# Causal depthwise convolution on block-diagonal weights, inverse roots as powers on GpSimd, and rows 4 to 15 of x loaded from one queue

### Which function is being tuned?

```python
hn = rmsnorm(x, norm_mix_g)                      # mean of squares per token, rsqrt
za, zg, zu, zv = split(hn @ w_in + b_in, 4)      # 512 channels each
a = za * sigmoid(zg)                             # GLU
a = causal_depthwise_conv(a, conv_w) + conv_b    # 31 taps, each channel by itself
conv_out = silu(layernorm(a))
v = layernorm(gelu(zv))                          # rsqrt of the variance per token
gm_out = gelu(zu) * (W_s v + b_s)                # causal mixing inside chunks of 128 tokens
h = x + concat(conv_out, gm_out) @ w_out
h = h + cross_attention(rmsnorm(h), rmsnorm(mem))
h = h + swiglu(rmsnorm(h))
y = rmsnorm(h)
```

### Which lines change?

The gathered windows go. The Toeplitz weights are spread onto a block-diagonal 128x128 matrix (four 32x32 blocks, so four spreads for each channel group and not two), and two accumulating matmuls for each r read aTT itself, own block and block before. ScalarE does 6 of the 16 spreads and VectorE 10 (before, 4 and 4). The convolution of group 0 stands ahead of the last gate of the GLU, group 1 behind the GLU, groups 2 and 3 behind u(0); the transposes back and the biases move with them. The inverse roots of rows 4 to 15, of the halo and of v's variance become two GpSimd instructions each, an addition and a power. The squares of rows 4 to 7 stand between the first sigmoids, and TensorE transposes rows 4 to 7 behind the first tile's last gate. Rows 4 to 7 of x no longer come from SyncE's queue but from GpSimd's, behind the GLU's weights.

```diff
 # SyncE
-    rows(4)
-    rows(5)
-    sp.wait_ge(k.ld_win["q1"], 16)
-    rows(6)
-    rows(7)
-    windows(sp, k, 0, "first")
...
-    windows(sp, k, 0, "third")
-    windows(sp, k, 0, "last")
 # GpSimd
+    def inverse_root(out, mean, eps, *key):
+        np_, n = out.shape[0], out.shape[1]
+        i = pool.tensor_scalar(out=k.safe_t[0:np_, 0:n], in0=mean, scalar1=eps, scalar2=None, op0=ALU.add)
+        i.then_inc(k.safe.sem, k.safe.hit(*key))
+        pool.wait_ge(k.safe.sem, k.safe.count(*key))
+        return pool.tensor_tensor(out=out, in0=k.safe_t[0:np_, 0:n], in1=k.power_t[0:np_, 0:n], op=ALU.pow)
+
+    def finish1(lo, hi):
+        pool.wait_ge(k.stat.sem, k.stat.count(0, hi - 1))
+        i = inverse_root(k.rstd_t[:, 0, lo:hi], k.stat_t[:, 0, lo:hi], RMS_EPS, "rows", hi)
+        i.then_inc(k.prstd.sem, k.prstd.hit(hi))
+        pool.wait_ge(k.prstd.sem, k.prstd.count(hi))
...
-    for g in range(8, 12):
+    for g in range(4, 12):
         rows(g)
...
+    for g in range(4, 8):
+        finish1(g, g + 1)
...
+    finish1(8, 10)
+    finish1(10, 12)
...
+    finish1(12, 14)
+    finish1(14, 16)
 # TensorE
+    def conv(ch):
+        four = k.r1.take4("C", ch)
...
+        pe.wait_ge(k.tbda.sem, k.tbda.count(ch, 1 if ch < 2 else 0))
+        pe.wait_ge(k.tbd.sem, k.tbd.count(ch, 3))
+        pe.wait_ge(k.aT.sem, k.aT.count(NT1 - 1, ch))
+        for r in range(32):
+            b, n = four[r // 8]
+            for own in range(2):
+                i = pe.matmul(b.half[:, r * 64:(r + 1) * 64], lhsT=k.tbd_t[ch][:, r, own, :],
+                              rhs=k.aTT[:, ch, own:own + 64, r], start=(own == 0), stop=(own == 1))
...
         for c in range(3 if t == 0 else 0, 4):
+            if t == 3 and c == 3:
+                pe.wait_ge(k.aT.sem, k.aT.count("halo"))
+                conv(0)
             glu_gate(t, c)
             if t == 0:
-                A1(1, 2)
+                A1(1, 0)
             glu_value(t, c)
             if t == 0:
-                A1(1, 3)
+                for s in range(1, 4):
+                    A1(1, s)
...
+    conv_made(0)
+    conv(1)
+    pe.wait_ge(k.ld_win["uv0"], 16)
+    pe.wait_ge(k.ld_win["uv1"], 16)
+    v(0)
+    conv_made(1)
     u(0)
+    conv(2)
+    conv(3)
+    conv_made(2)
     v(1)
+    conv_made(3)
     mix(0)
 # ScalarE
-    square1(4)
-    square1(5)
-    finish(0, 4, 6)
-    square1(6)
-    finish(0, 6, 7)
-    square1(7)
-    finish(0, 7, 8)
     act.wait_ge(k.ld_vec, 16)
     for c in range(4):
         sigmoid(0, c)
+        if c < 2:
+            square1(4 + c)
+        elif c == 2:
+            square1(6)
+            square1(7)
     for g in range(8, 12):
         square1(g)
...
-    finish(0, 8, 12)
-    finish_h(0, 1, "halo", 32)
 # VectorE
+    glu(0, 0)
     scaled1(4)
+    glu(0, 1)
     scaled1(5)
     transposed1(4)
+    glu(0, 2)
+    scaled1(6)
     transposed1(5)
-    dve.wait_ge(k.ld_vec, 16)
-    scaled1(6)
     scaled1(7)
-    glu(0, 0)
     transposed1(6)
-    glu(0, 1)
     transposed1(7)
-    glu(0, 2)
     glu(0, 3)
...
+    expand(2, 1)
+    conv_rows(1)
     v_rows(0)
+    expand(3, 1)
     v_normal(0)
+    conv_rows(2)
+    conv_rows(3)
     v_rows(1)
```

More of the change, by code:

```diff
@@ L146, in declare @@
     k.bv_d = din("bv", [512])
-    k.vec_d = din("vec", [128, 40])
+    k.vec_d = din("vec", [128, 48])
     k.tz_d = din("tz", [128, 4, 32, 2, 32])
@@ L164, in declare @@
     k.ld_tz = [load("tz%d" % i) for i in range(3)]
-    k.ld_win01 = [load("windows_of_three_tiles_%d" % g) for g in range(2)]
-    k.ld_win2 = [[load("windows%d_%d" % (i, g)) for g in range(2)] for i in range(4)]
     k.ld_wout = load("wout")
@@ L189, in declare @@
     k.idb, k.one = flag("identity"), flag("a_one")
-    k.tbda = flag("third_toeplitz_spread")
+    k.tbda = flag("toeplitz_spread_by_act")
     k.stat, k.lnr, k.rstd = flag("sum_of_squares"), flag("log_mean_square"), flag("rstd_ready")
@@ L196, in declare @@
     k.gv, k.bn, k.mv = flag("gelu_v"), flag("v_partial_moments"), flag("v_moments")
-    k.lnv, k.rsv, k.vh = flag("v_log_variance"), flag("v_rstd"), flag("v_normal")
+    k.rsv, k.vh = flag("v_rstd"), flag("v_normal")
+    k.safe, k.power = flag("eps_added"), flag("power_made")
     k.lmean, k.lln, k.lrstd = flag("ln_mean"), flag("ln_log_variance"), flag("ln_rstd")
@@ L204, in declare @@
     k.half = flag("half_mean_square")
+    k.hrstd = flag("halo_rstd")
+    k.prstd = flag("rstd_by_pool")
     halves = [nc.alloc_psum_tensor("ps%s" % n, [128, 2048], F32) for n in "AB"]
@@ L221, in declare @@
     k.ones_b = tile("ones_b", p + 256, [128, 128], BF16)
-    k.vec = tile("vec", p + 512, [128, 40], F32)
+    k.vec = tile("vec", p + 512, [128, 48], F32)
+    p += 32
     k.stat_t = tile("stat", p + 672, [128, 4, NSUB], F32)
@@ L228, in declare @@
     k.mv_t = [tile("mv%d" % i, p + 1696 + 32 * i, [128, 4, 2], F32) for i in range(2)]
-    k.lnv_t = [tile("lnv%d" % i, p + 1760 + 32 * i, [128, 4], F32) for i in range(2)]
+    k.safe_t = tile("mean_and_eps", p + 1760, [128, 4], F32)
+    k.power_t = tile("power", p + 1792, [128, 4], F32)
     k.rsv_t = [tile("rsv%d" % i, p + 1824 + 32 * i, [128, 4], F32) for i in range(2)]
@@ L240, in declare @@
     k.tc = tile("tc", R3, [128, 2, 32, 2, 32], BF16)
-    k.tbd_t = [tile("tbd%d" % i, at, [128, 32, 2, 64], BF16) for i, at in enumerate((R4, R4 + 8 * KB, R6))]
+    k.tbd_t = [tile("tbd%d" % i, at, [128, 32, 2, 128], BF16) for i, at in enumerate((R4 + 16 * KB, R4, R2))]
     k.tbd_t.append(k.tbd_t[0])
-    k.win = [tile("win%d" % i, at, [128, 2, 2, 64, 32], BF16) for i, at in enumerate((R4 + 16 * KB, R2))]
     k.xhalo = tile("xhalo", R4 + 8 * KB, [128, D], F32)
@@ L273, in declare @@
     k.ah_t = tile("ah", R6 + 20 * KB + 768, [128, 4, 32], BF16)
-    k.ytmp = [tile("ytmp%d" % i, R6 + 10 * KB + 2 * KB * i, [128, 512], F32) for i in range(2)]
+    k.ytmp = [tile("ytmp%d" % i, (R6 + 6 * KB if i < 2 else R4 - 4 * KB) + 2 * KB * i, [128, 512], F32) for i in range(4)]
     k.gz = [tile("gz%d" % i, R6 + 6 * KB + 2 * KB * i, [128, 512], F32) for i in range(2)]
@@ L327, in declare @@
     return k
[L330 to L365, removed]
 def sync_program(sp, k):
@@ L490, in pool_program, with rstd_v @@
     w_in_v = k.w_in_d.rearrange("(k p) n -> p k n", p=128)
+    def inverse_root(out, mean, eps, *key):
[9 more added lines that the diff above has]
+        pool.wait_ge(k.prstd.sem, k.prstd.count(hi))
+    def rstd_v(t):
+        pool.wait_ge(k.mv.sem, k.mv.count(t, 3))
+        if t >= 2:
+            pool.wait_ge(k.vh.sem, k.vh.count(t - 2, 3))
+        i = inverse_root(k.rsv_t[t % 2][:], k.mv_t[t % 2][:, :, 1], LN_EPS, "v", t)
+        i.then_inc(k.rsv.sem, k.rsv.hit(t))
+        pool.wait_ge(k.rsv.sem, k.rsv.count(t))
     def rows(g):
@@ L510, in pool_program @@
     pool.memset(k.ones_b[:], 1.0).then_inc(k.ones.sem, k.ones.hit())
+    pool.memset(k.power_t[:], -0.5).then_inc(k.power.sem, k.power.hit())
+    pool.wait_ge(k.power.sem, k.power.count())
+    for g in range(4, 8):
+        finish1(g, g + 1)
     for g in range(4, 8):
@@ L515, in pool_program @@
     pool.dma_start(out=k.w_uv[:, 0:4, :], in_=w_in_v[:, 0:4, 1024:2048]).then_inc(k.ld_win["uv0"], 16)
-    pool.wait_ge(k.rstd.sem, k.rstd.count("halo"))
+    finish1(8, 10)
+    finish1(10, 12)
+    pool.wait_ge(k.stat.sem, k.stat.count("halo"))
+    i = inverse_root(k.stath[0:32, 8:9], k.stath[0:32, 0:1], RMS_EPS, "halo")
+    i.then_inc(k.hrstd.sem, k.hrstd.hit())
+    pool.wait_ge(k.hrstd.sem, k.hrstd.count())
     pool.wait_ge(k.hs.sem, k.hs.count(0, 0))
@@ L526, in pool_program @@
     i.then_inc(k.hsx.sem, k.hsx.hit("gained"))
[L527 to L533, removed]
+    finish1(12, 14)
+    finish1(14, 16)
     for i in range(4):
         pool.wait_ge(k.tr_x[i], 16)
+    pool.wait_ge(k.tbda.sem, k.tbda.count(0, 1))
+    pool.wait_ge(k.tbd.sem, k.tbd.count(0, 3))
+    pool.dma_start(out=k.tc[:, 0], in_=k.tz_d[:, 2]).then_inc(k.ld_tz[1], 16)
     pool.dma_start(out=k.w_uv[:, 4:8, :], in_=w_in_v[:, 4:8, 1024:2048]).then_inc(k.ld_win["uv1"], 16)
[L537 to L542, removed]
+    pool.wait_ge(k.tbda.sem, k.tbda.count(1, 1))
+    pool.wait_ge(k.tbd.sem, k.tbd.count(1, 3))
+    pool.dma_start(out=k.tc[:, 1], in_=k.tz_d[:, 3]).then_inc(k.ld_tz[2], 16)
+    rstd_v(0)
+    pool.wait_ge(k.y.sem, k.y.count(3, NT1 - 1))
     pool.dma_start(out=k.w_out[:], in_=k.w_out_d.rearrange("(k p) n -> p k n", p=128)).then_inc(k.ld_wout, 16)
@@ L566, in pool_program @@
     conv_squares(1)
+    rstd_v(1)
     mixed(0)
+    rstd_v(2)
     mixed(1)
@@ L575, in pool_program @@
         i.then_inc(k.subp.sem, k.subp.hit(c))
+    rstd_v(3)
     conv_squares(2)
@@ L649, in glu_first @@
     def glu_first():
-        early = [k.r1.take("A1", 4 + s) for s in range(2)]
         six = []
@@ L659, in glu_first @@
         for q in range(8):
[L660 to L664, removed]
             if q % 2 == 0:
@@ L694, in halo @@
             i.then_inc(b.full, 1)
+    def conv(ch):
```

(134 more changed lines are left out.)

### Where does the old version spend its time?

How to read it: one execution, slowest core, us unless ns; L and a number is a source line. 1 busy time by engine, 2 the same in 40 slices (tenths; PEclk the granted TensorE clock), 3 DMA queues, 4 the chain that set the end, 5 groups by cost and what they waited for, 6 DMA issues and landing times.

```text
span 848.4 us, 12720 instructions; the slowest of 8 cores (840.2 to 848.4 us)
## 1 busy us (share of the span) xinstructions
PE 809.8 (95%) x4248; PEld 388.0 (46%) x4248; DVE 439.5 (52%) x676; ACT 300.5 (35%) x582; POOL 85.2 (10%) x102
## 2 busy tenths in 40 slices
PE   3887999999999999999999999999999999999996
PEld 2443564444466444434444444444444444444443
DVE  4577376788746766766533332333323323325447
ACT  3465366577963444442111111111111111134544
POOL 5031242562000000000100000000010000000000
PEclk9989899999999999999999999999999999999999
DMA  8998653009793799459780009400095000002114
GB/s 184 282 197 130 143 104 59 1 11 187 138 173 40 113 128 139 79 116 149 114 136 0 2 0 136 89 1 1 0 132 92 1 1 1 0 2 100 50 75 173
DMA packets 82431, 73.79 MB, mean 87 GB/s; under 512 B 56832, under 2 KB 65680, under 8 KB 82240
## 3 DMA queue, kind: packets, MB, share of 16 engines
q0 software_dynamic: 21360, 41.36, 29.9%
q1 hardware_dynamic: 61008, 31.62, 16.9%
HBM read 81.09 MB, written 8.39 MB: 105 GB/s over the span
## 4 chain that ended last, share of the span: by engine, by line
PE 87%; DMA 4%; issue 3%; DVE 3%; ACT 2%; POOL 0%; SPq 0%; DVEq 0%; ACTq 0%; POOLq 0%
PE psB L618 41%; PE psA L618 40%; DMA sb_h<-x 2%; DMA sb_hnT<-sb_hs1w 1%; PE psA L669 1%; PE psA L869 1%; PE psB L869 1%; DMA sb_win<-sb_aTT 1%; ACT sb_junk L991 1%; DVE sb_hs1w L1368 1%; PE psA L766 0%; PE psB L766 0%; PE psA L896 0%; PE psB L669 0%; PE psB L630 0%
## 5 line engine op out<-in xcount | busy, mean ns | idle before, releaser
L1580 DVE TENSOR_TENSOR sb_h<-psB,sb_h 128x512 f32<-128x512 f32 x111 | 75.6, 689 | 63.9 <-PE psB L618 63.9
L991 ACT ACTIVATE sb_junk<-sb_h 128x1024 bf16<-128x1024 f32 x63 | 66.5, 1055 | 74.1 <-DVE sb_h L1580 53.6
L1713 DVE TENSOR_TENSOR sb_hmid<-psA,sb_sg 128x512 bf16<-128x512 f32 x45 | 31.1, 691 | 114.8 <-PE psA L618 105.1
L1265 ACT ACTIVATE sb_sg<-psB 128x512 f32<-128x512 f32 x44 | 26.3, 597 | 175.2 <-PE psB L618 171.2
L1265 ACT ACTIVATE sb_sg<-psA 128x512 f32<-128x512 f32 x44 | 26.2, 597 | 169.5 <-PE psA L618 169.4
L618 PE MATMUL psB<-sb_wd,sb_hmid 128*128 128x512 bf16 x358 | 85.4, 379 | 0.0
L618 PE MATMUL psA<-sb_hnT,sb_wg 128*128 128x512 bf16 x352 | 83.1, 379 | 2.0 <-DMA sb_hnT<-sb_hs 2.0
L618 PE MATMUL psA<-sb_hnT,sb_wu 128*128 128x512 bf16 x360 | 85.0, 379 | 0.0
L618 PE MATMUL psA<-sb_wd,sb_hmid 128*128 128x512 bf16 x346 | 82.8, 379 | 1.4 <-DVE sb_hmid L1713 1.4
L1713 DVE TENSOR_TENSOR sb_hmid<-psB,sb_sg 128x512 bf16<-128x512 f32 x43 | 29.7, 691 | 104.4 <-PE psB L618 101.2
L618 PE MATMUL psB<-sb_hnT,sb_wg 128*128 128x512 bf16 x352 | 83.2, 379 | 0.0
(11 more groups left out here) (200 smaller groups left out, 965.9 us busy)
## 6 DMA issues: line engine op xcount, KB each, us to landing
out<-sb_yb SPq DMA_DIRECT2D x15, 512.0 KB, 2.7
sb_h<-x SPq DMA_DIRECT2D x8, 512.0 KB, 12.1
sb_h<-x POOLq DMA_DIRECT2D x8, 512.0 KB, 34.7
sb_wg<-ffn_w_gate_up POOLq DMA_DIRECT2D x2, 1536.0 KB, 15.5
sb_wu<-ffn_w_gate_up POOLq DMA_DIRECT2D x2, 1536.0 KB, 24.4
sb_wd<-ffn_w_down POOLq DMA_DIRECT2D x2, 1536.0 KB, 31.2
sb_w_glu<-w_in POOLq DMA_DIRECT2D x4, 512.0 KB, 20.9
sb_w_uv<-w_in POOLq DMA_DIRECT2D x2, 1024.0 KB, 16.3
```

Source lines behind the costliest of these rows:

```text
L991: i = act.activation(out=junk[:], in_=k.h[:, g, :], func=AF.Square, accum_out=k.stat_t[:, si, g:g + 1])
L1265: act.activation(out=k.sgb[m % 2][:], in_=b.f32(), func=AF.Silu).then_inc(b.out, 1)
L1580: i = dve.tensor_tensor(out=k.h[:, g, hf * 512:(hf + 1) * 512], in0=b.f32(), in1=k.h[:, g, hf * 512:(hf + 1) * 512], op=ALU.add)
L1713: dve.tensor_tensor(out=k.hmid[i % 2][:, c, :], in0=b.f32(), in1=k.sgb[m % 2][:], op=ALU.mult).then_inc(b.out, 1)
```

### How long did it take before?

| What | Before |
|---|---|
| time, median of 3 runs | 847.19 us (847.0 to 847.77) |
| span of the profiled execution, slowest core | 848.4 us |
| spans of the eight cores | 840.2 to 848.4 us |
| TensorE matmuls busy | 809.8 us, 95% |
| VectorE busy | 439.5 us, 52% |
| ScalarE busy | 300.5 us, 35% |
| GpSimd busy | 85.2 us, 10% |
| TensorE busy from 0 to 60 us | 39.61 us |
| TensorE busy from 60 to 120 us | 54.52 us |
| TensorE busy from 120 to 200 us | 78.18 us |

### What did the forecast say?

TensorE was taken to bound the kernel, busy 95% of the span, so gains could come only before 120 us. 7.0 + 0.9 - 2.5 gave about 5 us won: 842 us, range 836 to 849.

### Faster or slower?

Run time went up by 3.1%.

The changed kernel took 874.04 us (median of 4 runs, 873.74 to 875.69), against 847.19 us before (median of 3 runs, 847.00 to 847.77; a fourth, left out, took 885.65): a ratio of 1.0311 with a 95% interval of 1.0292 to 1.0331. It is slower by 26.9 us, and the forecast was 842 us.

The account below looks back on a forecast made before the run.

Parts of the forecast that it names:

- the convolution stays at 64 matmuls a group, about 3.8 us: Convolution on TensorE: the count of 64 matmuls a group and the time of about 3.8 us a group would not change.
- the 0.9 us that TensorE had waited for the gathers: TensorE's waits at the convolution, 0.26 us and 0.6 us more before the next group, were counted as 0.9 us won.
- The term for what lies behind: Behind 120 us: VectorE's six more spreads and twelve moved transposes about cancel 1.8 us of TensorE idle up to 200 us.
- the wait for the transposed rows 12 to 15: Before 120 us: without gathers sharing the DMA queue, TensorE's 4.61 us wait and slow matmuls behind go, 7.0 us won.
- the first tile: VectorE's scalings, products and copies in series take 12.5 us; second tile starts near 48.5 us, not 42.59 us.
- The net loss: First tile: the later second tile, less the old row 8 stall that largely goes, costs an estimated 2.5 us.
- TensorE's stall for row 8: In the second tile: about 3 us, then 16 matmuls in 6.20 us; largely goes as ScalarE sheds two table loads.
- The named way to the other side: VectorE holds up TensorE's banks between u(0) and mix(0), late second tile costs 6 us: 851 us; slower at all: 0.17.

### Why was the prediction wrong?

The forecast was 842 us (836 to 849) with a gain of 5 us; the kernel took 874.04 us, 26.9 us more than before.

**The step that failed: "the convolution stays at 64 matmuls a group, about 3.8 us".** A group takes 7.24 us, four of them 29.0 us and not 15.1 us. The count of matmuls was kept, but not what ran at the same time. Before, the two matmuls of a pair had 64 weight columns each and used the two halves of the array side by side; after, own block and block before are two full-width matmuls that follow each other. Either way a matmul reads 64 columns that lie 64 bytes apart, and takes about 113 ns for it. With both matmuls of a pair of the kernel before put on the same half of the array, a group went from 3.78 to 7.21 us; with adjacent columns in the kernel after, it went from 7.24 to 2.03 us. That is the main cause of the outcome: with the convolution cut to the own block, at 3.7 us a group, the cores' median span fell by 15.1 us, from 870.6 to 855.5 us, of the 26.6 us that it had grown by. The Trainium skill, page "TensorEngine Tiling (Array Packing)", section "Key Properties", says that different tiles of the array can load weights and multiply in parallel. The traces agree: 118 ns for a pair on two halves, 226 ns on one. The Trainium skill, page "SBUF — State Buffer", section "Door 1: The DMA port swizzle", says that reads which go to a new line of 16 bytes each time pay a penalty. The measured groups agree, with the full cost from 16 bytes on (7.60 us, against 2.03 us for adjacent columns). The same page of the Trainium skill counts distances of up to 8 bfloat16 elements as free. Here 4 elements already took 4.06 us, and the measurement decides.

Two things in the profile of before could have warned. The mixing's 32 matmuls, with weights of the same 128x64 on the two halves in turn and 128 adjacent columns, took 1.08 us, 34 ns each; a convolution matmul with half the columns took 59 ns, so something else set its time. And the weights' shape, 128*64 beside 128*128, said that half the array was free for a neighbour.

**What hung on it and was not in the sum: the clock behind the convolution.** The granted clock falls from 1.00 to 0.50 within a group of these slow matmuls. The convolution does not feel it (110 and 111 ns from start to start), but 15 matmuls of the GLU behind it took 5.49 us, and 3.40 us where the convolution read adjacent columns; 31 of v(0) and of v(1) took 7.68 and 8.55 us, and 31 of u(1), at the full clock, 6.85 us. That is 2.1 + 0.8 + 1.7, about 4.6 us. With the 13.9 us of the convolution itself, less the 0.9 us that TensorE had waited for the gathers (0.26 and 0.6 us ahead of the groups), which went as forecast, it comes to the 17.6 us, in the median of the cores, that were lost between the last GLU tile and u(1).

**The term for what lies behind was mis-sized, and its cause was another engine.** The forecast let VectorE's six more spreads and twelve transposes cancel against 1.8 us of TensorE's idle time, so that nothing was lost there. From u(1) through the first projections the cores lost 7.5 us, and TensorE's two waits there lead back to GpSimd's queue, not to VectorE's spreads and transposes: the roots of v stand in its queue in order, and the root of the last tile waits for v's last moments, with 4.04 us of squares and the product for the mixing behind it. TensorE's wait ahead of the projection grew from 1.82 to 4.89 us, and the matmuls behind it ran at a granted clock of 0.50 (199.7 to 204.0 us), with four in 1.87 us where four took 1.02 us before. With the squares put ahead of that root, the wait was 1.81 us, and the last mixing started 5.2 us earlier. An earlier wait, 1.87 us behind u(1), is read the same way from the trace: the product there begins at 157.62 us, behind 8.03 us of squares that came late because groups 2 and 3 of the convolution now stand behind u(0). No run undid this wait alone, so its cause is read and not tested.

**Right in mechanism, but of two cores only: the wait for the transposed rows 12 to 15.** The 7.0 us were read from the slowest core, and there they are gone. From the halo's matmuls to the row sums in the last GLU tile that core took 15.8 us before, and the slowest core after takes 8.6 us, 7.2 us less. But before, the other cores waited little, 1.4 us at most: the row sums began at 90.96 and 91.26 us on the two slowest cores and at 83.1 to 85.5 us on the six others; after, at 85.3 to 86.8 us on all. The kernel's time is that of its slowest core, so what two cores alone give back is worth about their distance to the rest, 848.4 - 844.0 = 4.4 us to the median, and not 7.0 us.

**Right in its sum, with one part missed: the first tile.** The second tile was put at 48.5 us and started at 48.31 us, for the reason that was given: VectorE scales rows 4 to 7 between the products. The net loss, put at 2.5 us, is 2.3 us at the halo's matmuls, 75.15 us before and 77.42 us after on the slowest cores. The forecast also let TensorE's stall for row 8, about 3 us, go, with the slow stretch behind it. The stall went, but the slow stretch moved to the start of the second tile, whose first 16 matmuls take 6.4 us. The queue that loads rows 4 to 7 has no part in it: with these rows back on the other queue the second tile started at 49.70 us.

**The named way to the other side did not happen either.** It had VectorE hold up the banks that TensorE writes to between u(0) and the first mixing, at 851 us; TensorE waits for no bank there. With adjacent columns, so with a fast convolution, TensorE did wait 2.59 us for VectorE's transposes ahead of v(1). Of the 26.6 us, 17.6 us come up between the last GLU tile and u(1), 7.5 us from u(1) through the first projections, and 1.5 us elsewhere.

### What carries over to other kernels?

Before a gather is replaced by a strided read, divide the time of the old matmuls by their columns: where that is far from a row of the same profile with adjacent columns and weights of the same shape, look whether the operand's layout sets the time; if it does, reckon with how many reads run side by side, not only with how many matmuls there are. An instruction moved to an engine that works in order brings its wait along: put it behind the work whose inputs are already there. And read a gain on more than the slowest core: what only two of eight cores wait for is worth about their distance to the others.

### What did the runs show of the hardware?

- A matmul of 64 moving bfloat16 columns took 32 ns with adjacent columns, 63 ns with columns 8 bytes apart, and 113 to 121 ns at 16, 24, 32 and 64 bytes (2.03, 4.06, 7.60, 7.57, 7.73 and 7.24 us for 64), and at 64 bytes the same at a granted clock of 1.00 and of 0.50 (110 and 111 ns from start to start).
- Two such slow matmuls on the two halves of the array took 118 ns together, and 226 ns on one half: on two halves the strided reads ran side by side.
- The granted clock fell from 1.00 to 0.50 while TensorE was busy without a gap, in matmuls that the stride slowed down (93.44 to 100.70 us of the trace after), and the 512-column matmuls behind them ran at 0.50.
- A power on GpSimd took 0.57 us for one column of 128 partitions and 1.05 to 1.52 us for four.
- In the run with adjacent columns the granted clock was mostly 0.81 from 131 to 290 us, neither of the two levels, and 31 matmuls of u(1) took 8.31 us, against 6.85 us in the kernel after. In one execution a single pair of cores had a mean clock of 0.953, and the six others, two of them on the same die, kept 0.984 to 0.987. The Trainium skill, page "TensorE: Matmul & The Clock Gate", section "Seeing it yourself", names a limit of 13/16, which is 0.8125, for a whole die. The level agrees; that it takes a whole die does not show in that execution.
